# An encoder layer on eight cores: the sample's projection tiles and two transforms run inside the down-projections

### Which function is being tuned?

```
z = rms_norm(h, g1) @ w_in;  q, k, v, u, g = split(z)
a = window_attention(rope(q), rope(k), v, sink) @ w_attn_out
f = real(fft2(u over the sequence and groups of 128 channels)) @ w_fourier
h = h + (sigmoid(g_a + b) * a + sigmoid(g_f + b) * f) @ w_out       (mixer)
h = h + square(relu(rms_norm(h, g2) @ w_mlp_up)) @ w_mlp_down       (MLP)
y = rms_norm(h, g3)
```

### What does the change do?

- The first part has the 33 prompt tiles and the first prompt's transform only.
- The first prompt's four stages are taken apart: four mixers run first, each storing its rows of h and of the transposed second norm to DRAM, then four MLPs load them again. In a mixer, the next stage's attention runs between the gate products, and the gate, attention and Fourier products have two PSUM banks each instead of four.
- Down-projections have 64 slots of four matmuls, and other work stands behind a slot: the second prompt's transform in stage 0, the sample's 66 tiles in stages 1 to 5, the sample's transform in stages 6 and 7.
- The weights come through one ring of eight 4 KB-a-partition buffers. In the last eight stages it carries the gate and output weights too (44 loads a stage instead of 32).
- GpSimd's queue converts the MLP weights during the mixers. Their rows in DRAM have a pitch of 2048 elements, as before.
- Sigmoid is taken as tanh with factors of one half; the sink is added from a small table.

```diff
+NRING, NCH = 8, 44
+WPITCH = 2048
...
+    wg_bf = scratch("wg_bf", [8, 128, 2048])
+    wout_bf = scratch("wout_bf", [4, 128, 2048])
+    wup_bf = scratch("wup_bf", [16, 128, WPITCH])
+    wdn_bf = scratch("wdn_bf", [16, 128, WPITCH])
...
+    RGM, RAFM, RNM = ("gm", banks[0:2]), ("afm", banks[2:4]), ("nm", banks[4:6])
+    RTL, RML, RFL = ("tl", banks[4:6]), ("ml", banks[6:8]), ("fl", banks[4:8])
...
+    begin = {}
+    st_, s_ = 1, 4
+    for i in range(SL.N):
+        if s_ > (55 if i in SL.ki else 58):
+            st_, s_ = st_ + 1, 4
+        begin[i] = (st_, s_)
+        SL.par[i] = st_ % 2
+        s_ += 6 if i in SL.ki else 3
...
+    for (F, kind, st, a, b) in ((FP[1], "A", 0, 3, 28), (FP[1], "B", 0, 36, 62), (FS, "A", 6, 2, 59), (FS, "B", 7, 2, 45),
+                                (FS, "C", 7, 47, 63)):
+        m0, m1 = F.first(kind), F.last(kind) + 1
+        for m in range(m0, m1):
+            f_begin[(F.tag, m)] = (st, a + (b - a) * (m - m0) // (m1 - m0))
...
+            def beside(st, slot):
+
+                for i in tiles_at(st, slot):
+                    pe_transposed(e, SL, i)
+                for i in tiles_at(st, slot - 6):
+                    pe_permuted(e, SL, i)
+                for i in tiles_at(st, slot - 2):
+                    pe_product_u(e, SL, i)
+                for i in tiles_at(st, slot - 3):
+                    pe_product_q(e, SL, i)
+                for i in tiles_at(st, slot - 4):
+                    pe_product_vk(e, SL, i)
+                for (F, m) in f_at(st, slot):
+                    pe_fourier(e, F, m, RFL)
...
+            for st in range(NM):
+                e.wait_ge(S_xnl[st % 2].sem, S_xnl[st % 2].after(st // 2))
+                for c in range(8):
+                    gated(st, c, RGM, RAFM)
+                e.wait_ge(S_wout.sem, V_WOUT)
+                out_product(st, wo_res)
+            for st in range(NM):
+                e.wait_ge(S_xnl[st % 2].sem, S_xnl[st % 2].after((st + NM) // 2))
+                for (what, f) in mixes[st]:
+                    if what != "U":
+                        attention(st + 1, what, f)
+                        continue
+                    up_product(st, f, RUP4 if f < 4 else RUP)
+                    if st == 0 and f in (1, 3):
+                        transposed(NM - 1, 2 + f // 2)
+                down_product(st)
+            for st in range(NM, NS):
+                e.wait_ge(S_xnl[st % 2].sem, S_xnl[st % 2].after((st + NM) // 2))
+                for c in range(8):
+                    gated(st, c, RG, RAF)
+                out_product(st, [ring2[ringed(e, st, 8 + k)] for k in range(4)])
+                up_early(st, 0, 2)
+                up_early(st, 2, 3)
+                up_early(st, 3, 4)
...
+                down_product(st)
...
+            for st in range(NM):
+                first_cast, n_cast = (0, 4, 12, 22)[st], (4, 8, 10, 10)[st]
+                for c in range(8):
+                    inside(st, c, 0)
+                    inside(st, c, 1)
+                    merged(st, c)
+                    for k in range(first_cast + n_cast * c // 8, first_cast + n_cast * (c + 1) // 8):
+                        cast_mlp(k)
+                    inside(st, c, 2)
```

More of the change, by code:

```diff
@@ new lines, in build_program @@
+    d_end = A.cur
+    TB_p = at("TB_p", [128, KA_P, 2, 2, NBO_P], BF16, xl_off)
+    TB_s = at("TB_s", [128, KA_S, 2, 2, 2, NBO_S], BF16, d_off)
+    tbs_bytes = KA_S * 8 * NBO_S * 2
+    y_off = d_off + tbs_bytes
+    assert y_off + 5 * 4096 <= d_end and xl_off + KA_P * 4 * NBO_P * 2 <= d_end
+    tmp_off = A.cur
+    tmps = [A.alloc([128, 512], F32) for _ in range(4)]
+    relu_off = A.cur
+    relus = [A.alloc([128, 512], F32) for _ in range(4)]
+    pts_off = A.cur
+    pts = [A.alloc([128, 512], BF16) for _ in range(4)]
@@ L357, in take, with stored, all_stored @@
         return b
[L362 to L376, removed]
+    def stored(e, slot, m):
+        s_ = slot[m % len(slot)]
+        e.wait_ge(s_.sem, s_.after(m // len(slot)))
+    def all_stored(e, slot, n):
+        for m in range(max(0, n - len(slot)), n):
+            stored(e, slot, m)
+    tiles_p = [dict(sq=0, src=meta[:, :], n=128, nu=NMETA, uto=[(s, u_p[s, 0:NMETA, :]) for s in range(2)], kvb=18,
+                    qt=None)]
+    ends = []
     for s in range(2):
@@ L389, in build_program @@
[L389 to L397, removed]
+            tiles_p.append(dict(sq=s, src=xp[s, j * 128:(j + 1) * 128, :], n=128, nu=128,
+                                uto=[(s, u_p[s, r0:r0 + 128, :])], kvb=j, qt=s * 16 + j))
@@ L457, in build_program @@
-    in_tail = [(FP[1], m) for m in range(len(FP[1].steps))]
+    where = [(i, q) for i in range(ends[0] + 5, N + 2) for q in range(4)]
+    slots_f = []
+    for m, s in enumerate(FP[0].steps):
+        if m and s[0] != FP[0].steps[m - 1][0]:
+            slots_f += [None] * 8
+        slots_f.append(m)
+        if s[0] == "B" and s[2] == 4:
+            slots_f.append(None)
+    for k, m in enumerate(slots_f):
+        if m is not None:
+            place.setdefault(where[k * len(where) // len(slots_f)], []).append((FP[0], m))
@@ new lines, in behind, with read_by_pe, pe_transposed @@
+    def behind(st, slot):
+        return ring_no(st, 28 + slot // 4) + NRING + 1
+    load_at = {}
+    for i in range(SL.N):
+        if i >= 3:
+            st, s = begin[i - 3]
+            load_at.setdefault(behind(st, s - 2), []).append(("x", i, 0))
+    def read_by_pe(e, S, i):
+        filled(e, S.key("vk" if i in S.ki else "u", i))
+    def pe_transposed(e, S, i):
+        n = S.tiles[i]["n"]
+        e.wait_ge(S.S_xn.sem, S.S_xn.after(i))
+        for hf in range(2):
+            b = take(e, S.rt, S.key("T", i, hf))
+            for k in range(4):
+                kt = hf * 4 + k
+                ins = e.matmul(b.tile[:, k * 128:k * 128 + n], lhsT=S.xns[i % len(S.xns)][0:n, kt * 128:(kt + 1) * 128],
+                               rhs=ident[0:n, 0:n], start=True, stop=True)
+            ins.then_inc(b.full, 1)
@@ new lines, in pe_product_u, with pe_product_q @@
+    def pe_product_u(e, S, i):
+        nu, xT = S.tiles[i]["nu"], S.xnT(i)
+        for hf in range(2):
+            freed(e, S.key("T", i, hf))
+        if i in S.ui:
+            b = take(e, S.rm, S.key("u", i))
+            for kt in range(8):
+                ins = e.matmul(b.tile[0:nu, :], lhsT=xT[:, kt, 0:nu], rhs=Wu[:, kt, :], start=(kt == 0), stop=(kt == 7))
+            ins.then_inc(b.full, 1)
+    def pe_product_q(e, S, i):
+        xT = S.xnT(i)
+        if i in S.qi:
+            b = take(e, S.rm, S.key("q", i))
+            for g in range(4):
+                for kt in range(8):
+                    ins = e.matmul(b.tile[:, g * 128:(g + 1) * 128], lhsT=Wqkv[:, kt, g * 128:(g + 1) * 128],
+                                   rhs=xT[:, kt, :], start=(kt == 0), stop=(kt == 7))
+            ins.then_inc(b.full, 1)
@@ new lines, in pe_product_vk @@
+    def pe_product_vk(e, S, i):
+        n, nu, xT = S.tiles[i]["n"], S.tiles[i]["nu"], S.xnT(i)
+        if i in S.ki:
+            b = take(e, S.rm, S.key("vk", i))
+            for kt in range(8):
+                e.matmul(b.tile[0:n, 0:128], lhsT=xT[:, kt, 0:n], rhs=Wqkv[:, kt, 640:768], start=(kt == 0), stop=(kt == 7))
+            for kt in range(8):
+                ins = e.matmul(b.tile[:, 128:128 + nu], lhsT=Wqkv[:, kt, 512:640], rhs=xT[:, kt, 0:nu],
+                               start=(kt == 0), stop=(kt == 7))
+            ins.then_inc(b.full, 1)
@@ new lines, in pe_permuted @@
+    def pe_permuted(e, S, i):
+        nu = S.tiles[i]["nu"]
+        if i in S.ki:
+            b, u = PS.at(S.key("vk", i))
+            m = S.ki[i]
+            e.wait_ge(S.S_kc.sem, S.S_kc.after(m))
+            e.matmul(b.tile[:, 256:256 + nu], lhsT=perm[:], rhs=S.kraws[m % len(S.kraws)][:, 0:nu],
+                     start=True, stop=True).then_inc(S.S_kp.sem, 1)
+        if i in S.qi:
+            m = S.qi[i]
+            b = take(e, S.rm, S.key("qp", i))
+            e.wait_ge(S.S_qraw.sem, S.S_qraw.after(m))
+            e.matmul(b.tile[:, :], lhsT=perm[:], rhs=S.qraws[m % len(S.qraws)][:, :], start=True, stop=True).then_inc(b.full, 1)
@@ new lines, in half_ready, with act_half @@
+    def half_ready(e, S, i, hf):
+        filled(e, S.key("T", i, hf))
+        j = i - len(S.xnTs[0])
+        if j >= 0:
+            read_by_pe(e, S, j)
+            if j in S.qi:
+                stored(e, S.S_xo, S.qi[j])
+    def act_half(e, S, i):
+        n = S.tiles[i]["n"]
+        half_ready(e, S, i, 0)
+        b, u = PS.at(S.key("T", i, 0))
+        e.activation(out=S.xnT(i)[:, 0:4, 0:n], in_=b.tile[:, :].rearrange("p (a b) -> p a b", a=4)[:, :, 0:n],
+                     func=AF.Copy).then_inc(b.free, 1)
@@ new lines, in dve_half, with act_copy_u @@
+    def dve_half(e, S, i):
+        n = S.tiles[i]["n"]
+        half_ready(e, S, i, 1)
+        b, u = PS.at(S.key("T", i, 1))
+        e.tensor_copy(out=S.xnT(i)[:, 4:8, 0:n],
```

(167 more changed lines are left out.)

2241 lines of the change are left out of this document (1223 added, 1018 removed).

### What did one profiled run look like?

The page is one execution under the profiler, slowest core; times in us unless marked ns, Lnnn a source line. Parts: engine busy times, 40 slices in busy tenths (PEclk is TensorE's granted clock), DMA queues, the critical chain, the costliest instruction groups (busy, mean ns, idle before and its releaser), DMA issues.

```text
span 3004.0 us, 49460 instructions; the slowest of 8 cores (2990.9 to 3004.0 us)
## 1 busy us (share of the span) xinstructions
PE 2715.7 (90%) x16357; PEld 1347.1 (45%) x16357; DVE 1351.4 (45%) x1906; ACT 1069.0 (36%) x2109; POOL 602.2 (20%) x700
## 2 busy tenths in 40 slices
PE   4777777855679999999999999999999999999998
PEld 3444445533234444444444454444444444444453
DVE  3655544433435263453624446253452634446242
ACT  3656543433323241323414134241432414234131
POOL 2343233522412120111202112120121201112000
PEclk9999887977689999999999999999999999999999
DMA  7676789697893523444343433523444243443423
GB/s 198 208 222 203 232 257 230 161 211 199 159 160 122 165 92 132 134 134 146 109 156 109 139 119 134 174 85 120 147 134 154 99 147 120 137 130 122 159 85 119
DMA packets 162914, 455.14 MB, mean 152 GB/s; under 512 B 34965, under 2 KB 55725, under 8 KB 161907
## 3 DMA queue, kind: packets, MB, share of 16 engines
q1 hardware_dynamic: 142303, 381.14, 39.8%
q0 software_dynamic: 17200, 59.13, 9.6%
q10 hardware_dynamic: 3168, 11.72, 1.0%
HBM read 400.03 MB, written 96.72 MB: 165 GB/s over the span
## 4 chain that ended last, share of the span: by engine, by line
PE 67%; SPq 2%; DVE 1%; issue 1%; ACT 1%; POOL 1%; another core or an unknown queue 0%; DMA 0%; DVEq 0%; ACTq 0%; POOLq 0%
PE ps L1375 22%; PE ps L1361 19%; PE ps L1313 10%; PE ps L1344 3%; PE ps L1327 3%; PE ps L1322 3%; PE ps L1269 2%; SPq L1406 2%; PE ps L1240 1%; PE ps L1296 1%; PE ps L1336 1%; PE ps L1262 1%; DVE xn L1552 1%; ACT junk L1471 0%
## 5 line engine op out<-in xcount | busy, mean ns | idle before, releaser
L1375 PE MATMUL ps<-sb,sb 128*128 128x512 bf16 x3072 | 666.9, 379 | 0.4
L1361 PE MATMUL ps<-sb,sb 128*128 128x512 bf16 x2688 | 610.8, 381 | 7.7 <-DMA sb<-wup_bf 7.7
L1375 PEld LDWEIGHTS ps<-sb,sb 128*128 128x128 bf16 x3072 | 299.7, 98 | 365.6 <-issue 5.9
L1361 PEld LDWEIGHTS ps<-sb,sb 128*128 128x128 bf16 x2688 | 261.5, 98 | 324.9 <-issue 17.8
L1565 DVE TENSOR_TENSOR sb<-ps,sb 128x512 f32<-128x512 f32 x192 | 131.2, 689 | 589.9 <-PE ps L1375 542.3
L1616 DVE TENSOR_TENSOR sb<-sb 128x512 bf16<-128x512 f32 x384 | 264.9, 714 | 288.9 <-ACT sb L1535 286.2
L1535 ACT ACTIVATE sb<-ps 128x512 f32<-128x512 f32 x384 | 225.4, 598 | 402.0 <-PE ps L1361 367.3
L1313 PE MATMUL ps<-sb,sb 128*128 128x512 bf16 x1536 | 348.7, 380 | 0.2 <-issue 0.2
L1636 POOL TENSOR_TENSOR sb<-sb,sb 128x512 bf16<-128x512 bf16 x184 | 210.8, 1165 | 683.7 <-ACT sb L1483 683.6
L1662 POOL TENSOR_TENSOR mT<-sb,sb 128x512 bf16<-128x512 f32 x96 | 121.2, 1263 | 1065.7 <-DVE sb L1599 1065.7
L1471 ACT ACTIVATE xn<-sb 128x1024 bf16<-128x1024 f32 x48 | 50.1, 1045 | 635.9 <-DVE sb L1565 635.9
(11 more groups left out here) (128 smaller groups left out, 2758.3 us busy)
## 6 DMA issues: line engine op xcount, KB each, us to landing
sb<-wup_bf SPq DMA_DIRECT2D x192, 512.0 KB, 3.3
sb<-wdn_bf SPq DMA_DIRECT2D x192, 512.0 KB, 3.3
sb<-xsr SPq DMA_DIRECT2D x81, 512.0 KB, 4.9
sb<-xp SPq DMA_DIRECT2D x64, 512.0 KB, 7.8
yp<-sb SPq DMA_DIRECT2D x32, 512.0 KB, 3.9
xnT_scr<-sb SPq DMA_DIRECT2D x48, 256.0 KB, 6.9
sb<-xnT_scr SPq DMA_DIRECT2D x12, 1024.0 KB, 13.2
us<-u_s SPq DMA_DIRECT2D x19, 432.0 KB
```

What stands on the lines that cost most here:

```text
L1361: ins = e.matmul(b.tile[:, :], lhsT=wups[j % 3][:, kt, (f % 2) * 128:(f % 2 + 1) * 128], rhs=xnT[st % 2][:, :, kt, :], start=(kt == 0), st ...
L1375: ins = e.matmul(b.tile[:, :], lhsT=actT[:, i * 4 + f, t * 128:(t + 1) * 128], rhs=wdns[j % 4][:, f, :], start=(i == 0 and f == 0), stop=( ...
```

### What were the times without the change?

| | before |
|---|---|
| median of three runs | 3000.89 us |
| profiled execution, span | 3004.0 us |
| TensorE busy | 2715.7 us, 90% |
| VectorE / ScalarE / GpSimd busy | 1351.4 / 1069.0 / 602.2 us |
| mean granted TensorE clock of the cores | 0.956 to 0.959 |
| first attention matmul of the stages (line 1240) | 775.8 us |
| DMA, mean of the span | 152 GB/s |

### Did it help?

Change in run time: -3.2%.

The kernel after took 2908.12 us (median), the kernel before beside it 3001.93 us: a ratio of 0.9677, 95% interval 0.9658 to 0.9696, or 97 us less. In some executions the cores of one die or of both are slowed (in one of 3070.81 us, cores 0 to 3 stood at a clock of 0.91, the others at 0.97): ratios leave those out, and where a kernel has no others, its time is read from cores of a die that was not slowed.

A forecast was written before the change was run, and what follows sets the result against it. TensorE was taken to bound most of the kernel, except the first 775 us. The sum was 3001 - 465 + 280 + 45 = 2861 us; the prediction was 2855 us, range 2785 to 2935.

The forecast's parts named there:

- The step on the first part: Ahead of the twelve stages: 60 us of start and 33 tiles at 7.5 us, some 310 us instead of 775, saving 465.
- The step on the moved work: Between matmuls of down-projections: work moved from the first part comes back at its TensorE time, about 280 us.
- The fifth taken off for the full clock: In the moved work's TensorE time: a fifth less, because a back-to-back stream at full clock is shorter.
- VectorE's share from 1060 us on: Behind the first part: VectorE 45% busy, so it can take 4 us per moved tile.
- The step on the conversions: In four mixers of about 70 us each: MLP weight casts fill the DMA engines; 30 us allowed for stalls.
- the last 15 us: Behind the first part: 15 us of stalls for the transforms' round trips and the first late load of the sample's transform.
- The rival of a slower kernel: Mixers wait on DMA, the clock drops, moved steps stall TensorE for evacuation: 200 us added, 3060 us; chance of slower 0.06.
- Streaming the gate and output weights: In the weight loads: nothing allowed for streaming these weights, since DMA stood at 0.39.

### Why was the prediction right, and why 53 us too optimistic?

The direction, the range (2785 to 2935 us) and the main terms of the account held. The likeliest time of 2855 us was 53 us below the measured 2908 us; the sum itself gave 2861 us, and no reason was given for the 6 us between.

**The main cause of the gain** is that the sample's tiles and two of the three transforms left a first part in which TensorE wasn't the bound. They went in between matmuls where TensorE is the bound, and there they cost about TensorE's own time, less than the time they had taken before. The first part fell from 775.8 to 287.2 us (488.6 us), and everything behind it rose by 382.2 us. That the first part was not paced by TensorE is shown from both sides. With seven eighths of the sample's products left out, 137 us of TensorE work, the kernel before kept its time (ratio 0.9984, interval 0.9965 to 1.0002). With 112 us of products added it grew by about 60 us. The same 112 us added in the down-projections cost 111.2 us. What paces the first part was not isolated: TensorE waits there for VectorE's norms, with VectorE only 193 us busy of 355. Both tests were made on the sample's tiles, which filled the first 355 us. That the transforms gained in the same way is read from the busy time only (36 of 85 us in the last stretch of the first part) and was not tested. Nor were the other parts of the change tested one by one (mixers apart from MLPs, the weights' ring, fewer banks, the sigmoid taken as tanh). A stage that carries nothing takes 181.6 us after and 181.5 before, so none of the gain comes from such stages.

**The step on the first part** (60 us of start and 33 tiles at 7.5 us, 310 instead of 775 us) was right and a little cautious: 287.2 us. The first tile's transposes ran at 38 us and the last one's at 251 us, 6.7 us a tile, and 36 us followed before the first attention.

**The step on the moved work** (280 us, TensorE's time at full clock) was right: about 260 us by the counts, at a rate that the doubled products confirm (0.214 us each). The fifth taken off for the full clock fits the u products: 0.269 us each in the earlier trace rows, where the first part's clock was 0.86 on average, and 0.216 us by the counts above. TensorE's busy time behind the first part grew by 286 us. Leaving out seven eighths of the products in the down-projections gave back only 82 of 137 us, since then TensorE waits for the tiles' norms (21.7 us became 56.5 us) and what it still does takes longer, so the kernel sits near the point where the tiles' other work would show. (VectorE's share from 1060 us on, given as 45%, is 44% by its row.)

**The step on the conversions** (of the MLP weights to bf16, 30 us allowed for what they hold up in the mixers) was right in size: without them 29 us went. It was not right in the place. They left the mixers nearly alone, 5.8 us of three, and cost 20.9 us around the start of the first MLP, whose weight blocks came late. The mixers took 78 us each where 70 had been assumed.

**The step that failed is the last 15 us** of the sum, "for the transforms' round trips and the first late load", which brought the waits to 45 us in all. Beyond TensorE's own time the later part grew by about 122 us, and with the conversions' 29 us taken off, about 93 us remain where 15 had been allowed. Named by the trace are these:
- 21.7 us of waits at the first sample tile of five down-projections. Nearly all of it is three waits of 6.9 us, in the stages whose up-projections have the next attention between them: its reciprocal (3.35 us) and a table load (1.28 us) stand ahead of the tile's norm. In the two stages without attention the same wait takes 0.5 us. Starting these tiles six slots later, together with an earlier load of the sample's transformed rows, gave back 19 us.
- About 15 us in stage 8 (196.9 instead of 181.5 us), where the transformed rows are loaded only behind the store of the stage before. TensorE waits 13.4 us; 7.1 us went with the earlier load.
- 18.3 us for the inputs of the second attention, in the first mixer. They are asked for when the first attention ends, with the DMA engines near full (share 0.94 over those 30 us). A wait of the same kind had taken 8.7 us before, and without the conversions 13.5 us were left, so most of it does not come from the conversions.

The other waits, each of a few microseconds (12.9 us in all for the transforms' second-step loads, 7.6 us for merged rows, 6.2 us for an evacuation), make up another part. The remainder, some 20 us, fits TensorE's busy time beyond the counted work (286 against about 260 us). The granted clock of 0.50 to 0.61 over 4 us behind six waits of 4.1 to 12.6 us is a likely reason, but it was not isolated.

**The rival of a slower kernel** (mixers starved by DMA at a low clock, 3060 us) did not come: the clock in the mixers was 0.95, four of them took 311.5 us, and the moved products of u waited for no evacuation. Streaming the gate and output weights cost nothing that shows, as forecast: such a stage takes 181.6 us, with the DMA share at 0.48 instead of 0.40.

### What carries over to other kernels?

Work in a badly filled stretch can pay by moving into the stream of the bounding engine even where that engine has no slack: here 488.6 us went and 382.2 us came back. Charge it its own time there, and credit the time of the stretch it leaves, not its busy time. Then list every place where the moved work has to start cold (first tile behind a phase, first load behind a store, first block behind a burst of transfers), and charge each one its whole dependent chain across the engines, with what stands ahead of it in each engine's program: here 7 us for a tile behind an attention, 0.5 us for the same tile without one, and 13 to 21 us for late loads. To test which engine paces a stretch, add work to it as well as take work away; taking away can change the bound, as it did here (21.7 us of waits for norms became 56.5 us).

### What did the runs show of the hardware that was not expected?

- In the kernel before with seven eighths of the sample's products left out, TensorE was busy for 155 of the first 355 us instead of 253, the clock granted there was 0.59 instead of 0.96, and a matmul of 512 columns took 563 ns on average instead of 389 (the group over the same stretch). The time of the kernel did not move (ratio 0.9984), so the low clock there cost nothing that shows.
- While the DMA engines were full, the issuing queue stood too. From 600 to 625 us the DMA share was 1.02. At 611.65 us the issue of one weight load held SyncE's queue for 13.38 us, up to 625.03 us. The store behind it in its program was issued at 625.18 us and held the queue for another 7.31 us. The medians of the two kinds are 0.32 and 0.33 us, and with the conversions left out the longest issues of an MLP weight load and of such a store took 0.93 and 0.33 us. The two in the kernel after, start and length:

```profile
611.65 13.38 SPq L1623
...
625.18 7.31 SPq L1651
```
